# A hybrid decoder step on one core: a router with split logits, a gather over full rows, and residual rows computed on GpSimd

## The chip, the core and the metric

The kernel runs as one program on one core of a Trainium2 chip. The metric is the device time of the whole program in microseconds; the median of three runs before the change is 1612.77 us (1612.44 to 1612.82).

## What is computed

One inference step of a two-layer decoder over 264 token rows (256 of a prompt, 8 samples) of width 1024. Layer 0 is a gated DeltaNet with a dense SwiGLU, layer 1 a short convolution with a mixture of eight experts. Each sublayer ends in a LayerNorm of ALPHA * x + sublayer(x). The change lies between the end of layer 1's token mixer and the start of its experts:

```python
hp = layer_norm(ALPHA * hp + mp, ln_g[i, 0], ln_b[i, 0])
...
def moe_swiglu(x, w_router, w_gu, w_down):
    logits = (x @ w_router).astype(jnp.float32)
    top_v, top_i = lax.top_k(logits, TOP_K)
    gates = jax.nn.softmax(top_v, axis=-1)
    combine = jnp.einsum('...k,...ke->...e', gates, jax.nn.one_hot(top_i, N_EXPERTS, dtype=jnp.float32))
    y = jnp.zeros_like(x)
    for e in range(N_EXPERTS):
        y = y + swiglu(x, w_gu[e], w_down[e]) * combine[..., e:e + 1].astype(x.dtype)
    return y
...
hp = layer_norm(ALPHA * hp + fp, ln_g[i, 1], ln_b[i, 1])
```

## The kernel before

The program is written engine by engine: each engine has one block with its own instructions in the order in which they run, and semaphores tie the blocks together. Nothing is reordered.

**Weights.** All weights pass through SBUF in slots of 1 MB (128 x 2048 float32). SyncE loads a slot into one of seven `raw` buffers; ScalarE writes its upper part, rounded to float32r, into one of three `high` buffers (`split_high`); VectorE writes the rest, raw minus high, over the raw slot (`split_low`, output `low`). TensorE multiplies the high part of the weights with the high and the low part of the activations, then the low part of the weights with the high part. `slot_used` counts finished slots and gives the buffers back: `split_high` of a slot waits until the slot three places earlier is used.

**End of the token mixer.** Slots SCO0 to MOE0-1 (four slots, `i` = 0 to 3) are the mixer's output projection (`dense_slot`, 48 matmuls of 264 columns into two banks). After each slot VectorE adds the two banks to the residual `xres` (`add_residual`, counted by `res_ready`), which is held with the 1024 features on partitions, in eight tiles `k`.

**Router.** `row_tiles(k)` transposes two of these feature tiles into token rows in PSUM, for three token tiles `tt` (128, 128 and 8 rows); one half of the width lies in banks 4 to 6, the other in banks 0, 1 and 7. VectorE takes mean and variance of the rows from PSUM (`row_stats`, `bn_aggr`), ScalarE writes the normalised rows `xn`. The router's logits are 24 small matmuls (three token tiles by eight `k`, eight columns each) into bank 2, and VectorE corrects them by mean and variance. Then VectorE ranks the logits and selects two experts per token (`sel`), TensorE counts seats (the products with `upper` and `ones` into bank 5), VectorE makes `onehot` (token to seat in expert 0) and the row numbers `row_i` of each token in a DRAM table `tok`. `keep_dense(count, b)` issues matmuls of 512 columns whose result nobody reads.

**First expert and table.** TensorE gathers expert 0's tokens by matmuls of `xn` with `onehot` (two halves of four feature tiles `d`, three token tiles each, the third over 8 rows), VectorE scales and shifts them (`normed`, output `xf`), ScalarE rounds them (`xgh`), VectorE takes the rest (`low_half`, output `xgl`). GpSimd meanwhile scatters all rows `xn` into `tok` by six indirect DMAs; later experts read their rows from there. VectorE also computes the softmax gates, and the residual rows of the last LayerNorm, `acc` = ALPHA * (xn * gamma + beta), three token tiles with two instructions each.

**Experts.** Eight jobs of 42 slots follow. In the first unit of a job TensorE uses four slots for gate and up (two each, `u` = 0), then four more for `u` = 1, and so on. VectorE's program order is that of its block: the low splits of the loop, from slot MOE0+3 on, stand behind the gates and `acc`.

## Time and profile before

| what | value |
|---|---|
| median of three runs | 1612.77 us |
| profiled execution, own time | 1612.64 us |
| its span, first to last instruction | 1610.9 us |
| TensorE busy | 1564.9 us, 97% of the span |
| VectorE busy | 1288.0 us, 80% |
| ScalarE busy | 1052.2 us, 65% |
| GpSimd busy | 103.9 us, 6% |
| mean granted TensorE clock | 0.989 |

Times within the profile are microseconds from the start of the span. The profiled execution takes 1.7 us more than its span, and lies 0.13 us under the median. PE is TensorE's matmuls, DVE is VectorE, ACT is ScalarE and POOL is GpSimd; L345 is line 345 of the program. A matmul of float32 operands appears as two in the trace. The idle time in brackets at the end of a row is that of the engine just before the row, with the instruction that ended it.

### The profile page before, as it was taken

What the parts mean: (1) busy time and instruction counts of PE and PEld (TensorE: products, weight loads), DVE (VectorE), ACT (ScalarE), POOL (GpSimd) and SP (SyncE); (2) the same over time, 40 slices, a digit from 0 to 9 for tenths busy, and PEclk for the clock granted to TensorE, in tenths of its full rate; (3) what the DMA queues carried; (4) which work ended last, traced back from release to release, by engine and by line L of the source; (5) the groups of instructions that cost most, each with busy time, mean ns of one, the idle gap of its engine ahead of it and who ended that gap; (6) DMA issues with size and microseconds to landing.
All of it is one profiled execution on the core that took longest, in us unless ns stands there. A gap on an engine that the chain in (4) does not pass through costs nothing.

```text
span 1610.9 us, 23679 instructions
## 1 busy us (share of the span) xinstructions
PE 1564.9 (97%) x8965; PEld 1356.3 (84%) x8965; DVE 1288.0 (80%) x1295; ACT 1052.2 (65%) x963; POOL 103.9 (6%) x155
## 2 busy tenths in 40 slices
PE   8899999999999999999999999999999999999995
PEld 7799989999999997888888888888888888888883
DVE  5786545688546768889889889889889889889897
ACT  5984334676325455777777777778778778777772
POOL 3105000011000011000000000000000000003100
PEclk9999999999999999999999999999999999999998
DMA  9747604598555547999999999999999999999991
GB/s 280 232 134 260 242 2 154 167 289 312 187 164 183 184 132 268 379 372 364 383 369 363 383 370 364 382 370 364 382 369 366 382 368 366 382 368 364 391 397 48
DMA packets 227446, 476.66 MB, mean 296 GB/s; under 512 B 9692, under 2 KB 69100, under 8 KB 227081
## 3 DMA queue, kind: packets, MB, share of 16 engines
q1 hardware_dynamic: 216040, 435.66, 75.6%
q0 software_dynamic: 11344, 40.12, 7.4%
q8 instruction: 45, 0.74, 0.2%
q14 instruction: 17, 0.14, 0.0%
HBM read 449.74 MB, written 26.24 MB: 295 GB/s over the span
## 4 chain that ended last, share of the span: by engine, by line
PE 90%; ACT 5%; DVE 3%; issue 1%; DMA 0%; DVEq 0%; SPq 0%; ACTq 0%
PE bank L2085 13%; PE bank L2082 13%; PE bank L2081 13%; PE bank L2110 13%; PE bank L385 10%; PE bank L2116 6%; PE bank L391 5%; PE bank L1956 2%; PE bank L2093 2%; PE bank L1784 1%; PE bank L1805 1%; PE bank L1961 1%; ACT high L345 1%; PE bank L1802 1%; PE bank L396 1%
## 5 line engine op out<-in xcount | busy, mean ns | idle before, releaser
L350 DVE TENSOR_TENSOR low<-raw,high 128x2048 fp32r<-128x2048 f32 x405 | 923.3, 2290 | 170.5 <-ACT high L345 170.0
L345 ACT ACTIVATE high<-raw 128x2048 fp32r<-128x2048 f32 x405 | 775.1, 1917 | 320.0 <-PE bank L2085 105.3
L2081 PE MATMUL bank<-high,xgh 128*128 128x512 f32 x896 | 359.9, 402 | 0.6 <-DVE xgl L1518 0.6
L2082 PE MATMUL bank<-high,xgl 128*128 128x512 f32 x896 | 356.2, 398 | 0.0
L2085 PE MATMUL bank<-low,xgh 128*128 128x512 f32 x896 | 247.5, 398 | 3.4 <-DVE low L350 3.4
L2085 PEld LDWEIGHTS bank<-low,xgh 128*128 128x128 f32 x896 | 168.8, 189 | 47.5 <-DVE low L350 7.0
L2081 PEld LDWEIGHTS bank<-high,xgh 128*128 128x128 f32 x896 | 169.3, 189 | 39.4 <-issue 1.0
L2082 PEld LDWEIGHTS bank<-high,xgl 128*128 128x128 f32 x896 | 169.3, 189 | 38.9
L385 PE MATMUL bank<-xhb,high 128*128 128x266 f32 (+1 forms) x752 | 158.6, 292 | 3.6 <-ACT tail_nat L874 2.2
L385 PE MATMUL bank<-xlb,high 128*128 128x266 f32 (+1 forms) x752 | 155.4, 288 | 0.0
L2110 PE MATMUL bank<-high,hth 128*128 128x512 f32 x448 | 140.6, 395 | 0.0
L2110 PE MATMUL bank<-high,htl 128*128 128x512 f32 x448 | 138.8, 391 | 0.0
L385 PEld LDWEIGHTS bank<-xhb,high 128*128 128x128 f32 x752 | 119.4, 192 | 6.1 <-ACT tail_nat L874 2.4
L2116 PE MATMUL bank<-low,hth 128*128 128x512 f32 x448 | 120.0, 390 | 0.0
L385 PEld LDWEIGHTS bank<-xlb,high 128*128 128x128 f32 x752 | 119.1, 192 | 0.0
L391 PE MATMUL bank<-xhb,low 128*128 128x266 f32 (+1 forms) x752 | 100.6, 286 | 0.0
L2110 PEld LDWEIGHTS bank<-high,htl 128*128 128x128 f32 x448 | 84.1, 188 | 18.9
L2116 PEld LDWEIGHTS bank<-low,hth 128*128 128x128 f32 x448 | 84.1, 188 | 18.3
L2110 PEld LDWEIGHTS bank<-high,hth 128*128 128x128 f32 x448 | 82.9, 188 | 17.1
L391 PEld LDWEIGHTS bank<-xhb,low 128*128 128x128 f32 x752 | 96.1, 189 | 0.1
L985 ACT ACTIVATE sgx<-bank 128x512 f32<-128x512 f32 x56 | 33.6, 599 | 42.5 <-PE bank L2085 42.4
L666 POOL TENSOR_TENSOR flag<-flag 128x1 f32<-128x1 f32 x1 | 1.2, 1176 | 863.5 <-DMA tok<-ysb 863.5
(412 smaller groups left out, 1599.8 us busy)
## 6 DMA issues: line engine op xcount, KB each, us to landing
raw<-in_moe_w_gu_dram SPq DMA_DIRECT2D x224, 1024.0 KB, 5.4
raw<-in_moe_w_down_dram SPq DMA_DIRECT2D x112, 1024.0 KB, 5.2
raw<-in_ffn_w_gu_dram SPq DMA_DIRECT2D x22, 1024.0 KB, 5.4
raw<-in_gdn_w_in_dram SPq DMA_DIRECT2D x16, 1024.0 KB, 11.5
tok<-zeros POOLq DMA_DIRECT2D x26, 512.0 KB, 18.1
raw<-in_sc_w_in_dram SPq DMA_DIRECT2D x12, 1024.0 KB, 5.1
raw<-in_ffn_w_down_dram SPq DMA_DIRECT2D x11, 1024.0 KB, 4.9
s<-in_state_gdn_S_dram POOLq DMA_DIRECT2D x8, 512.0 KB, 7.1
```

Of the source, the lines that this page charges most:

```text
L345: eng.activation(high[:, n % SPLIT, :], raw[:, n % RAW, :], ACT.Copy).then_inc(high_ready, 1)
L350: eng.tensor_tensor(low[:, n % RAW, :], raw[:, n % RAW, :], high[:, n % SPLIT, :].bitcast(F32), ALU.subtract).then_inc(low_ready, 1)
L385: pe.matmul(out[t], wh[:, k, f[t]], act_[:, k, :], start=k == 0 and act_ is act_h, stop=False)
L391: last = pe.matmul(out[t], wl[:, k, f[t]], act_h[:, k, :], start=False, stop=k == KT - 1)
L985: act.activation(sgx[:, u % 2, :], bank[2 * (u % 2)][:, :], ACT.Silu).then_inc(sgx_ready, 1)
L1956: pe.matmul(bank[d][:, 0:N], wh[:, k, 128 * d:128 * d + 128], act_[:, f + k, :], start=f + k == 0 and act_ is hh, stop=False)
L2081: pe.matmul(out, xgh[:, 4 * kh + k, :], wh[:, k, :], start=kh + k == 0, stop=False)
L2082: pe.matmul(out, xgl[:, 4 * kh + k, :], wh[:, k, :], start=False, stop=False)
L2085: last = pe.matmul(out, xgh[:, 4 * kh + k, :], wl[:, k, :], start=False, stop=kh == 1 and k == 3)
L2093: last = pe.transpose(bank[6 + u % 2][:, 128 * q:128 * q + 128], hx[:, u % 2, 128 * q:128 * q + 128], idn)
L2110: pe.matmul(bank[4 + g][:, :], src[:, u % 2, hs], wh[:, k, 512 * g:512 * g + 512], start=u + kh + k == 0 and src is hth, stop=False)
L2116: last = pe.matmul(bank[4 + g][:, :], hth[:, u % 2, hs], wl[:, k, 512 * g:512 * g + 512], start=False, stop=u == UNITS - 1 and kh + k == 2)
```

## The change

Five edits are made together.

The logits are computed in two parts: tiles `k` 0 to 3 ahead of the last dense slot, into bank 3, from where VectorE copies them to `part_a`; tiles 4 to 7 after the last `row_tiles`, into bank 2, with two fillers ahead of them, two within, and 13 behind. The last dense slot works bank by bank (`turn`), and the third `row_tiles` stands between its two banks. Two VectorE instructions add the parts.

The gather takes 128 rows in all three token tiles; rows beyond 8 of the third are zero.

The residual rows `acc` are computed by GpSimd behind the scatters, from `vec2_g` and `vec2_b` that GpSimd multiplies by ALPHA earlier.

The gates stand behind the second half of expert 0's tokens and behind the low split of slot MOE0+2.

The statistics are taken over quarters of the width.

```diff
-            if between is None:
+            if between is None and turn is None:
...
             for t in range(2):
+                if t and turn is not None:
+                    turn()
                 for k in range(KT):
                     pe.matmul(out[t], wh[:, k, f[t]], act_h[:, k, :], start=k == 0, stop=False)
                     pe.matmul(out[t], wh[:, k, f[t]], act_l[:, k, :], start=False, stop=False)
...
+            pool.wait_ge(vec_in, 64)
+            step(pool.tensor_scalar(vec2_g[:, :], vec2_g[:, :], ALPHA, None, ALU.mult))
+            step(pool.tensor_scalar(vec2_b[:, :], vec2_b[:, :], ALPHA, None, ALU.mult))
...
+            step.wait()
+            for tt in range(3):
+                step(pool.tensor_tensor(acc[:, tt, :], xn[:, tt, :], vec2_g[:, :], ALU.mult))
+            step.wait()
+            for tt in range(3):
+                pool.tensor_tensor(acc[:, tt, :], acc[:, tt, :], vec2_b[:, :], ALU.add).then_inc(acc_ready, 1)
+            pool.wait_ge(acc_ready, 3)
             pool.wait_ge(scattered, 96)
...
-            def row_stats(h):
+            def row_stats(q):
                 for tt in range(3):
                     p = 128 if tt < 2 else NS
-                    dve.wait_ge(xn_psum, 3 * h + tt + 1)
-                    step(dve.bn_stats(stats[0:p, tt, h, :], bank[row_bank(tt, h)][0:p, :]))
+                    dve.wait_ge(xn_psum, 3 * q + tt + 1)
+                    step(dve.bn_stats(quarters[0:p, tt, q, :], bank[row_bank(tt, q // 2)][0:p, 256 * (q % 2):256 * (q % 2) + 256]))
...
                 if n == SCO0 + 2:
-                    row_stats(0)
+                    dve.wait_ge(logit_psum, 2)
+                    step(dve.tensor_copy(part_a[:, 0:2, :], bank[3][:, 0:16].rearrange("p (t e) -> p t e", t=2)))
+                    dve.tensor_copy(part_a[0:NS, 2, :], bank[3][0:NS, 16:24]).then_inc(part_ready, 1)
+                    dve.wait_ge(scaled, 2 * KT)
+                    for q in range(3):
+                        row_stats(q)
             dve.wait_ge(const_ready, 8)
-            row_stats(1)
+            row_stats(3)
...
-            dve.wait_ge(logit_psum, 1)
+            dve.wait_ge(part_ready, 1)
+            dve.wait_ge(logit_psum, 3)
+            step(dve.tensor_tensor(part_a[:, 0:2, :], part_a[:, 0:2, :], bank[2][:, 0:16].rearrange("p (t e) -> p t e", t=2), ALU.add))
+            step(dve.tensor_tensor(part_a[0:NS, 2, :], part_a[0:NS, 2, :], bank[2][0:NS, 16:24], ALU.add))
...
             low_half(0, 0)
+            normed(0, 1)
+            low_half(0, 1)
+            split_low(dve, MOE0 + SPLIT - 1)
             dve.wait_ge(ex_ready, 1)
...
-            normed(0, 1)
-            low_half(0, 1)
-            split_low(dve, MOE0 + SPLIT - 1)
-            dve.wait_ge(xn_ready, 6)
-            dve.wait_ge(vec_in, 64)
-            for tt in range(3):
-                step(dve.scalar_tensor_tensor(acc[:, tt, :], xn[:, tt, :], ALPHA, vec2_g[:, :], ALU.mult, ALU.mult))
-            step.wait()
-            for tt in range(3):
-                step(dve.scalar_tensor_tensor(acc[:, tt, :], vec2_b[:, :], ALPHA, acc[:, tt, :], ALU.mult, ALU.add))
...
+            def logit_sums(b, first, end):
+                for tt in range(3):
+                    n_tok = 128 if tt < 2 else NS
+                    for k in range(first, end):
+                        last = pe.matmul(bank[b][0:n_tok, 8 * tt:8 * tt + 8], xres[:, k, 128 * tt:128 * tt + n_tok],
+                                         gbw[:, k, 0, :], start=k == first, stop=k == end - 1)
+                    if b == 2 and tt == 0:
+                        keep_dense(2, 3)
+                return last
...
+            def third_tiles():
+                pe.wait_ge(part_ready, 1)
+                pe.wait_ge(res_ready, 22)
+                row_tiles(4)
...
                     row_tiles(2)
-                dense_slot(pe, n, 2 * (i % 2), yh, yl, y_arrives if i == 0 else None)
-            pe.wait_ge(res_ready, 22)
-            row_tiles(4)
+                    logit_sums(3, 0, 4).then_inc(logit_psum, 1)
+                dense_slot(pe, n, 2 * (i % 2), yh, yl, y_arrives if i == 0 else None, turn=third_tiles if i == 3 else None)
             pe.wait_ge(res_ready, 24)
             row_tiles(6)
...
             pe.wait_ge(high_ready, MOE0 + 1)
-            keep_dense(7, 3)
+            keep_dense(2, 3)
+            logit_sums(2, 4, KT).then_inc(logit_psum, 1)
+            keep_dense(13, 3)
...
-                        n_tok = 128 if tt < 2 else NS
-                        last = pe.matmul(heads(2 + g)[:, d % 4, :], xn[0:n_tok, tt, 128 * d:128 * d + 128], onehot[0:n_tok, tt, :],
+                        last = pe.matmul(heads(2 + g)[:, d % 4, :], xn[:, tt, 128 * d:128 * d + 128], onehot[:, tt, :],
                                          start=tt == 0, stop=tt == 2)
```

TensorE from the end of the last dense slot to the first seat product, before the change (line 1991 is `row_tiles`, 2022 the logits, 2030 the fillers):

```order
L1991 MATMUL bank<-ident,xres 128x128 [waits res_ready]
L1991 MATMUL bank<-ident,xres 128x128 x3
L1991 MATMUL bank<-ident,xres 8x128 x2
L1991 MATMUL bank<-ident,xres 128x128 [waits res_ready]
L1991 MATMUL bank<-ident,xres 128x128 x3
L1991 MATMUL bank<-ident,xres 8x128 x2
L2022 MATMUL bank<-gbw,xres 128x8 x16
L2022 MATMUL bank<-gbw,xres 8x8 x8
L2030 MATMUL bank<-high 128x512 [waits high_ready]
L2030 MATMUL bank<-high 128x512 x6
L2037 MATMUL bank<-sel,upper 128x32 [waits sel_ready,xn_ready]
```

The same place with the change (2007 is `row_tiles`, 2015 the logits, 2025 the fillers; the first row is the slot's last):

```order
L409 MATMUL bank<-yh,low 128x264 x8
L2007 MATMUL bank<-ident,xres 128x128 [waits res_ready]
L2007 MATMUL bank<-ident,xres 128x128 x3
L2007 MATMUL bank<-ident,xres 8x128 x2
L2025 MATMUL bank<-high 128x512 [waits high_ready]
L2025 MATMUL bank<-high 128x512
L2015 MATMUL bank<-gbw,xres 128x8 x4
L2025 MATMUL bank<-high 128x512 x2
L2015 MATMUL bank<-gbw,xres 128x8 x4
L2015 MATMUL bank<-gbw,xres 8x8 x4
L2025 MATMUL bank<-high 128x512 x13
L2061 MATMUL bank<-sel,upper 128x32 [waits sel_ready,xn_ready]
```

One `row_tiles` and half of the logits have left the stretch behind the slot, and ten fillers have come.

VectorE from the end of the gates to the first low split of the expert loop, before (1512 is `normed`, 1518 `low_half`, 350 `split_low`, 1560 and 1563 `acc`):

```order
L1552 SCALAR_TENSOR_TENSOR gate_bm<-seat_b,gate_ab 128x3 [waits dve_step]
L1553 TENSOR_SCALAR seat_b<-seat_b 128x3
L1512 TENSOR_SCALAR xf<-bank,vecs 128x128 [waits xg_psum]
L1512 TENSOR_SCALAR xf<-bank,vecs 128x128 x3
L1518 TENSOR_TENSOR xgl<-xf,xgh 128x512 [waits xgh_ready]
L350 TENSOR_TENSOR low<-raw,high 128x2048 [waits high_ready]
L1560 SCALAR_TENSOR_TENSOR acc<-xn,vec_g 128x1024 [waits vec_in,xn_ready]
L1560 SCALAR_TENSOR_TENSOR acc<-xn,vec_g 128x1024 x2
L1563 SCALAR_TENSOR_TENSOR acc<-vec_b,acc 128x1024 [waits dve_step]
L1563 SCALAR_TENSOR_TENSOR acc<-vec_b,acc 128x1024 x2
```

VectorE with the change, from the second half's `xgl` to the first rows of the gates (1555 on; 13 more of them follow, then the loop's low splits):

```order
L1540 TENSOR_TENSOR xgl<-xf,xgh 128x512 [waits xgh_ready]
L352 TENSOR_TENSOR low<-raw,high 128x2048 [waits high_ready]
L1555 TENSOR_TENSOR gates<-gates,sel 128x24 [waits ex_ready]
L1557 TENSOR_REDUCE top<-gates 128x3 [waits dve_step]
L1559 TENSOR_SCALAR top<-top 128x3 [waits dve_step]
L1561 RECIPROCAL top<-top 128x3 [waits dve_step]
```

The gates have moved from ahead of the second half to behind the low split, and the six `acc` instructions are gone from VectorE.

GpSimd behind the clearing of `ysb`, with the change (659 is the scatter; before, only rows like the first two stood here, followed by the load of the number of rounds):

```order
L659 DMA tok<-xn,row_i 3328x1024 [waits rows_ready,zero_out,xn_ready,y_sb]
L659 DMA tok<-xn,row_i 3328x1024 x5
L664 TENSOR_TENSOR acc<-xn,vec_g 128x1024 [waits pool_step]
L664 TENSOR_TENSOR acc<-xn,vec_g 128x1024 x2
L667 TENSOR_TENSOR acc<-acc,vec_b 128x1024 [waits pool_step]
L667 TENSOR_TENSOR acc<-acc,vec_b 128x1024 x2
```

Six GpSimd instructions with two SBUF operands each now follow the scatters.

## Rows read from the trace of the kernel before

**Rows 1.** The page: TensorE's busy line, and the chain that ended last, by engine.

```profile
PE 1564.9 (97%) x8965; PEld 1356.3 (84%) x8965; DVE 1288.0 (80%) x1295; ACT 1052.2 (65%) x963; POOL 103.9 (6%) x155
...
PE 90%; ACT 5%; DVE 3%; issue 1%; DMA 0%; DVEq 0%; SPq 0%; ACTq 0%
```

**Rows 2.** Windows: length, busy time (instructions) by engine, PEclk, DMA share, GB/s.

```profile
596.00:602.00 6.00, 6.00 (x41) 4.91 (x40) 3.57 (x18) 5.52 (x8) 0.00 (x0) 0.72 0.03 9
...
620.00:630.00 10.00, 6.60 (x20) 4.93 (x19) 10.00 (x7) 4.55 (x3) 0.00 (x0) 0.70 0.65 242
640.00:660.00 20.00, 20.00 (x90) 16.23 (x90) 17.70 (x11) 14.42 (x9) 0.00 (x0) 1.00 1.01 371
```

**Rows 3.** TensorE's timeline: start, length, line, operands, count, idle before it.

```profile
591.26 0.82 PE L1991 MATMUL bank<-ident,xres 128*128 128x128 f32 x6
592.28 0.87 PE L1991 MATMUL bank<-ident,xres 128*128 128x128 f32 x6 [0.21 <-DVE xres L1268]
593.00 4.12 PE L2022 MATMUL bank<-gbw,xres 128*128 128x8 f32 x48
...
600.14 0.30 PE L2037 MATMUL bank<-sel,upper 128*128 128x32 f32 x2
...
602.13 8.51 PE L2058 MATMUL bank<-onehot,xn 128*128 128x128 f32 x48
610.57 0.50 PE L2081 MATMUL bank<-high,xgh 128*128 128x512 f32 x1
...
614.25 0.50 PE L2081 MATMUL bank<-high,xgh 128*128 128x512 f32 x1 [0.60 <-DVE xgl L1518]
...
625.40 2.08 PE L2085 MATMUL bank<-low,xgh 128*128 128x512 f32 x4 [3.40 <-DVE low L350]
627.28 0.63 PE L2081 MATMUL bank<-high,xgh 128*128 128x512 f32 x1
...
631.66 0.40 PE L2081 MATMUL bank<-high,xgh 128*128 128x512 f32 x1
```

**Rows 4.** VectorE's timeline of the same stretch.

```profile
592.83 1.88 DVE L1419 BATCH_NORM_STATS2 stats<-bank 128x6 f32<-128x512 f32 x3 [0.60 <-PE bank L1991]
...
597.15 0.48 DVE L1454 SCALAR_TENSOR_TENSOR logits<-bank,rstd_n,over 128x8 f32<-128x8 f32 x3 [0.72 <-PE bank L2022]
...
599.49 0.18 DVE L1470 SCALAR_TENSOR_TENSOR sel<-rank,valid 128x24 f32<-128x24 f32 x1
...
606.46 1.37 DVE L1512 TENSOR_SCALAR xf<-bank,vecs 128x128 f32<-128x128 f32 x4 [1.91 <-PE bank L2058]
...
609.13 0.18 DVE L1530 TENSOR_TENSOR gates<-gates,sel 128x24 f32<-128x24 f32 x1
...
611.26 1.36 DVE L1512 TENSOR_SCALAR xf<-bank,vecs 128x128 f32<-128x128 f32 x4
...
613.92 2.28 DVE L350 TENSOR_TENSOR low<-raw,high 128x2048 fp32r<-128x2048 f32 x1
...
623.07 6.69 DVE L350 TENSOR_TENSOR low<-raw,high 128x2048 fp32r<-128x2048 f32 x3
```

**Rows 5.** The logits' line alone, 593.00 to 596.55: matmuls over full token tiles, then PEclk.

```profile
593.00:596.55 3.55, 3.55 (x32) 3.54 (x32) 1.00 0.81 289
```

**Rows 6.** Single lines: count, shortest/middle/longest duration in ns, first and last start.

```profile
L1167 DVE TENSOR_TENSOR TT<-ident,TT x4: 691/692/3500, 139.2 to 146.0; 128x512 f32<-128x512 f32 x4
L574 POOL TENSOR_TENSOR qkv<-qkv,gB x1: 2391/2391/2391, 141.1 to 141.1; 128x1024 f32<-128x1024 f32 x1
L631 POOL TENSOR_SCALAR_AFFINE_SELECT valid<-valid x1: 1522/1522/1522, 573.7 to 573.7; 128x8 f32<-128x8 f32 x1
L652 POOL DMA_INDIRECT tok<-xn,row_i x6: 869/954/1407, 604.9 to 611.7; - x6
```

**Rows 7.** VectorE's timeline at the two places where lines 1167 and 631 lie.

```profile
140.58 3.50 DVE L1167 TENSOR_TENSOR TT<-ident,TT 128x512 f32<-128x512 f32 x1
...
572.89 2.29 DVE L350 TENSOR_TENSOR low<-raw,high 128x2048 fp32r<-128x2048 f32 x1 [0.92 <-ACT high L345]
```

More of the change, by code:

```diff
@@ L240, in hybrid_step @@
         final_ohT = place("final_ohT", [128, N], at=tab_at + 4864)
+        quarters = place("quarters", [128, 3, 4, 6], at=region + 90 * D + 1600)
+        part_a = place("part_a", [128, 3, EX], at=tab_at + 6048)
         seat_b = place("seat_b", [128, 3], at=region + 90 * D + 1536)
@@ L293, in hybrid_step @@
         stail_psum, stail_sb, stail_out = sem("stail_psum"), sem("stail_sb"), sem("stail_out")
-        sgb_psum, nmr_ready, onehot_ready, xf_ready = (
-            sem("sgb_psum"), sem("nmr_ready"), sem("onehot_ready"), sem("xf_ready"))
+        part_ready, nmr_ready, onehot_ready, xf_ready = (
+            sem("part_ready"), sem("nmr_ready"), sem("onehot_ready"), sem("xf_ready"))
         logit_psum, top_ready, ex_ready, sel_ready, rank_psum, tiles_ready, xn_psum, xn_ready = (
@@ L370, in first_slot, with dense_slot @@
             last.then_inc(slot_used, 1)
-        def dense_slot(pe, n, b, act_h, act_l, arrive=None, between=None, half=None):
+        def dense_slot(pe, n, b, act_h, act_l, arrive=None, between=None, half=None, turn=None):
             wh = high[:, n % SPLIT, :].rearrange("p (k f) -> p k f", k=KT)
@@ L397, in dense_slot @@
                     pe.matmul(out[t], wh[:, k, f[t]], act_l[:, k, :], start=False, stop=False)
-                    if k % 3 != 2:
+                    if between is not None and k % 3 != 2:
                         between(t, k - k // 3)
@@ L402, in dense_slot @@
                 for k in range(KT):
-                    if k in (3, 6):
+                    if between is not None and k in (3, 6):
                         between(t, 5 + k // 3)
@@ L1430, in _ @@
                 if n == SCO0 + 1:
[L1431 removed]
+                    dve.wait_ge(logit_psum, 1)
                     step(dve.tensor_copy(sgb[:, :, :], bank[7][:, 0:16].rearrange("p (a e) -> p a e", a=2)))
                 if n == SCO0 + 2:
[L1434 removed]
+                    dve.wait_ge(logit_psum, 2)
[4 more added lines that the diff above has]
+                        row_stats(q)
             dve.wait_ge(const_ready, 8)
[L1436 removed]
+            row_stats(3)
             step.wait()
@@ L1439, in _ @@
                 p = 128 if tt < 2 else NS
-                ins = dve.bn_aggr(moments[0:p, tt, :], stats[0:p, tt, :, :].rearrange("p g s -> p (g s)"))
+                ins = dve.bn_aggr(moments[0:p, tt, :], quarters[0:p, tt, :, :].rearrange("p g s -> p (g s)"))
             ins.then_inc(var_ready, 1)
@@ L1453, in _ @@
                 p = 128 if tt < 2 else NS
-                step(dve.scalar_tensor_tensor(logits[0:p, tt, :], bank[2][0:p, 8 * tt:8 * tt + 8], rstd_n[0:p, tt:tt + 1],
+                step(dve.scalar_tensor_tensor(logits[0:p, tt, :], part_a[0:p, tt, :], rstd_n[0:p, tt:tt + 1],
                                               over[0:p, 0, tt, :], ALU.mult, ALU.add))
@@ L1607, in expert @@
                         p = 128 if tt < 2 else NS
+                        dve.wait_ge(acc_ready, 3)
                         dve.wait_ge(a_in, 48)
@@ L1992, in row_tiles, with keep_dense @@
                                             xres[:, q, 128 * tt:128 * tt + n_tok], idn)
-                    if k % 4 == 2:
-                        last.then_inc(xn_psum, 1)
+                    last.then_inc(xn_psum, 1)
+            def logit_sums(b, first, end):
[7 more added lines that the diff above has]
+                return last
+            def keep_dense(count, b):
+                block = high[:, MOE0 % SPLIT, :]
+                for i in range(count):
+                    pe.matmul(bank[b][:, :], block[:, 0:128], block[:, 512:1024], start=True, stop=True)
+            def third_tiles():
+                pe.wait_ge(part_ready, 1)
+                pe.wait_ge(res_ready, 22)
+                row_tiles(4)
             def y_arrives(k):
@@ L2006, in _ @@
                                          start=k == 0, stop=k == KT - 1)
-                    last.then_inc(sgb_psum, 1)
+                    last.then_inc(logit_psum, 1)
                 if i >= 2:
@@ L2013, in _ @@
                     row_tiles(2)
-                dense_slot(pe, n, 2 * (i % 2), yh, yl, y_arrives if i == 0 else None)
-            pe.wait_ge(res_ready, 22)
-            row_tiles(4)
+                    logit_sums(3, 0, 4).then_inc(logit_psum, 1)
+                dense_slot(pe, n, 2 * (i % 2), yh, yl, y_arrives if i == 0 else None, turn=third_tiles if i == 3 else None)
             pe.wait_ge(res_ready, 24)
             row_tiles(6)
-            for tt in range(3):
-                n_tok = 128 if tt < 2 else NS
-                for k in range(KT):
-                    last = pe.matmul(bank[2][0:n_tok, 8 * tt:8 * tt + 8], xres[:, k, 128 * tt:128 * tt + n_tok], gbw[:, k, 0, :],
-                                     start=k == 0, stop=k == KT - 1)
-            last.then_inc(logit_psum, 1)
-            def keep_dense(count, b):
-                block = high[:, MOE0 % SPLIT, :]
-                for i in range(count):
-                    pe.matmul(bank[b][:, :], block[:, 0:128], block[:, 512:1024], start=True, stop=True)
             pe.wait_ge(high_ready, MOE0 + 1)
-            keep_dense(7, 3)
+            keep_dense(2, 3)
+            logit_sums(2, 4, KT).then_inc(logit_psum, 1)
+            keep_dense(13, 3)
             pe.wait_ge(xn_ready, 3)
```

2 lines of the change are left out of this document (removed).

## The prediction

> **What bounds the kernel now.** I read the page first: TensorE is busy for 97% of the span and holds 90% of the chain that ended last [rows 1]. So only what makes TensorE wait, or run at a lower clock, moves the time. The windows then show where that happens near the change. In the steady expert loop TensorE is busy for all 20 us at clock 1.00, and VectorE for 17.70 of them; around the router and the first expert slots the granted clock averages 0.72 and 0.70 [rows 2], that is, it falls to the lower of its two levels for part of each stretch. TensorE's timeline shows four losses there [rows 3]. The gather takes 8.51 us for 48 matmuls. The second expert slot waits 0.60 us for `xgl`. The fourth waits 3.40 us for a low split, because VectorE was busy with `acc`: that split begins only at 623.07 [rows 4]. And the fifth slot runs at the low clock, 4.38 us from its start at 627.28 to the sixth at 631.66. A slot has 12 matmuls, and six slots four transposes besides, so the steady window's 90 instructions in 20 us [rows 2] are 7.1 slots: 2.81 us each, 0.235 per matmul.
>
> The sum is made against the profiled execution's own 1612.64 us, 0.13 us under the median of 1612.77. A difference of 0.2%, 3.2 us, is about what can be told from no change.
>
> **Last dense slot and logits.** Full-row logit matmuls come every 0.111 us (32 in 3.55 us [rows 5]); all 48 take 4.04 us [rows 3]. Half of them, 2.0 us, now stand ahead of the slot, and six transposes, 0.72 us by their start-to-start time [rows 3], inside it; with 0.2 us for two more switches of shape the slot ends 2.9 us later, at 594.2. The copy to `part_a` is hidden: it follows the previous low split, and the transposes that need it come three microseconds into the slot. Behind the slot TensorE now has nothing to do while VectorE adds the residual, 1.02 us (591.26 to 592.28, formerly covered by transposes [rows 3]); then come transposes 0.72, four fillers 1.0, half the logits 2.0 and switches 0.3 us. The logits end at 599.3, 2.2 us later than 597.1.
>
> Quarters cost VectorE, per instruction, between half of the old 0.63 us (1.88 for three [rows 4]) and all of it; I take 0.36. That shortens the last statistics by 0.8 us. It earns nothing, since VectorE already waited 0.72 us for the logits [rows 4], and these are now later. The two adds cost 0.3 us. From the logits' arrival to the end of `sel` are 2.5 us [rows 4], so `sel` is ready at 602.2. Thirteen fillers of 0.235 us each end at 602.5. The seat product moves from 600.14 to 602.5: **+2.4 us**.
>
> **Gather.** Eight-row matmuls save nothing in themselves; the mean pitch is 0.177 us [rows 3] where full rows run at 0.111 [rows 5]. If the alternation of shapes is the cause, 48 full ones take 5.3 us, **-3.1 us**, half of it for the first half. At least it costs nothing: the upper bound is the old 8.51. I take the full-row pitch. The gather starts at 604.5; its halves are ready at 607.5 (before 606.46) and 610.2.
>
> **Gates.** VectorE's chain of gates, 609.13 to 611.26 [rows 4], no longer stands before the second half. First half: `xf`, ScalarE's rounding and `xgl` take 2.75 us (606.46 to about 609.2), so TensorE's first expert slot starts at 610.3 (before 610.57), the second at 613.2 without a wait (before 614.25): **-1.05 us** so far. The third slot's low split is done at 615.2, needed at 617.9. The gates then run to 617.4.
>
> **Residual rows.** VectorE loses 7 us of `acc` (616.2 to 623.07 [rows 4]). If nothing took their place, the fourth slot's low split would run at 618.5 and be ready by 620.8, just when TensorE wants it. The 3.40 us wait, the slow rest of that slot (1.88 us for four matmuls, 625.40 to 627.28, instead of 0.94) and the slow fifth slot (1.57 us too long) would go: with the other terms the sixth slot starts 7.2 us earlier.
>
> But GpSimd now has six instructions over 1024 columns with two SBUF operands. The one such row, line 574, took 2.39 us, so six take 14.3 us. While it ran, one of four equal VectorE instructions with two SBUF operands, line 1167, took 3.50 instead of 0.69 us [rows 6]; it had begun at 140.58, before GpSimd's at 141.1 [rows 6, 7]. It lost 2.8 us to a GpSimd instruction of 2.39 us. The low split also reads two SBUF operands. The reverse is in the trace too: a GpSimd instruction over 8 columns, line 631, took 1.52 us and ended with the low split of 572.89 to 575.18 [rows 6, 7]. So the engines lock each other out, and 14.3 us of GpSimd replace 7 us of VectorE. The six scatters, 0.87 to 1.41 us each with 0.3 between [rows 6], start at 604.9 + 2.4 = 607.3; two of them meet two-operand VectorE instructions, so they end at 616.1 to 617.2. GpSimd's first product falls on the end of the gates or just behind them.
>
> Three orders follow. (a) The engines take turns from the fourth slot's low split on. That split is done at 621.8, and each later one 4.5 us on (2.39 and the split's own 2.3, less overlap) until GpSimd's six are through: the ninth slot's at 644.2, its matmuls at 645.1. Before, the ninth slot ended at 631.66 + 4 x 2.81 + 0.4 for transposes = 643.3. So +1.85 us, 1614.5. (b) GpSimd keeps its turn for the three products, 617.2 to 624.3, and later for the three sums. The fourth slot's split is done at 626.5, 1.1 us later than before, and the clock falls as before. Three splits run back to back until 630.9; then VectorE turns to a product from PSUM, GpSimd takes its three sums, and the seventh slot's split is done at 640.2, where TensorE wants it at 637.9: 2.3 us more. So +3.4 us, 1616.0. (c) The products fall into the gates, each short two-operand instruction of which then waits for one. Five of the six from 616.1 on end at 628.1, the fourth slot's split at 630.5 instead of 625.35: with the slow clock after it as before +5.3 us, 1617.9. I take (b), the middle one: a VectorE instruction that had begun first still waited for the whole GpSimd instruction.
>
> The Trainium skill ("SBUF — State Buffer", section "Who interferes with whom") says that a VectorE instruction with two SBUF inputs and a GpSimd instruction that reads SBUF exclude each other, and that whichever issues first blocks the other for its whole length. By that rule order (a) would hold, 1614.5; by line 1167, where the earlier one waited, (b).
>
> GpSimd's two products with ALPHA run at 576.5, each at most 2.39 us (line 574 has two SBUF operands, they have one), where TensorE runs dense slots with their splits done a slot ahead: nothing. Zero rows in the gather and the `acc_ready` wait late in the last job cost nothing.
>
> **Sum.** 1612.64 - 7.2 (all gains with the router's +2.4 in them) + 10.6 (lockout in order (b)) = **1616.0 us**.
>
> **Rivals.** *No lockout:* the low splits run as before and the sum is 1612.64 - 7.2 = 1605.4 us, faster. For it: the scatters did not lengthen the low split of 613.92 (2.28 us [rows 4]). Against it: line 1167. It decides if GpSimd's six instructions cost VectorE less than about 7 us in all. *The lockout hits the gates*, order (c): 1617.9 us, up to 1621 if GpSimd's first product comes before the gates begin; it decides if the scatters end before 616. *The clock falls in the router again:* the windows had 0.72 there with 4 us of unbroken logit matmuls [rows 2, 3]. Now fillers break them, but TensorE idles 1 us first. At the low clock six or seven fillers take 0.43 us instead of 0.235, some 1.4 us: 1617.4. *The gather's pitch is not the shapes':* 3 us on top, 1619.
>
> **Chances.** Forecast (orders (a) and (b)) 0.45; gates hit 0.2; clock or gather 0.1; no lockout, or a small one, 0.25. The likeliest case's own range is 1614 to 1617.5. The range is 1605 to 1620 us, from the case without lockout to the gates' case; it leaves out little more than one in ten. Faster by over 0.2% (under 1609.5): 0.24. Within 0.2%: 0.29, mainly order (a). Slower (over 1616.0): 0.47.
>
> **What would show it.** Gather of 48 in 5.3 us; second expert slot near 613.2; six GpSimd rows of 2.4 us or longer; low splits of 4 us and more between 617 and 643, or VectorE rows of the gates that last microseconds; a TensorE wait for a low split at about 621. The prediction is wrong if low splits stay at 2.29 us while GpSimd's products run, or if they take turns without TensorE losing its clock and less is lost than in (a).

## The result, and the profile after

The changed kernel takes 1622.20 us (median of 5 runs, 1620.38 to 1623.61), the kernel before 1612.82 us (median of 5, 1612.44 to 1616.17): a ratio of 1.0053, 95% interval 1.0043 to 1.0064, 0.53% slower. That is 8.5 us by the ratio and 9.4 us by the medians. The forecast was 1616.0 us, 3.2 us above the 1612.77 of before, with a range up to 1620: the sign was right, the loss two and a half to three times as large as forecast, and the time 2.2 us beyond the range.

Single executions of one kernel differ by several us (27 of the kernel before lie between 1609.54 and 1615.70). The profiled execution of the changed kernel took 1623.14 us with a span of 1620.8; it ran 2.0 us late well ahead of the change (ScalarE's 39th high split starts at 382.28, against 380.34 before). So about 2.0 us are taken off when a start in it is set against one of before. The five executions took 2.3 to 2.9 us more than their spans, where those of the kernel before take 1.7 to 1.8; some 0.8 us of the loss lies outside the span, and why stays open.

The page's busy line, which answers to the first of [rows 1]:

```profile
PE 1564.9 (97%) x8975; PEld 1358.7 (84%) x8975; DVE 1296.2 (80%) x1299; ACT 1052.0 (65%) x963; POOL 124.2 (8%) x163
```

TensorE is busy for 1564.9 us, to the tenth what it was; the span is 9.9 us longer. So all that was lost within the span is idle time of TensorE. VectorE shows more work than before, 8.2 us, although six instructions of 7 us in all have left it.

TensorE's timeline, as [rows 3]; the last three rows are the fourth slot's low part and the starts of the fifth and sixth slot:

```profile
597.20 0.87 PE L2007 MATMUL bank<-ident,xres 128*128 128x128 f32 x6 [0.86 <-DVE xres L1282]
...
599.73 1.23 PE L2015 MATMUL bank<-gbw,xres 128*128 128x8 f32 x16
600.89 3.25 PE L2025 MATMUL bank<-high 128*128 128x512 f32 x13
604.02 0.38 PE L2061 MATMUL bank<-sel,upper 128*128 128x32 f32 x2
...
606.10 5.62 PE L2081 MATMUL bank<-onehot,xn 128*128 128x128 f32 x48
612.08 0.50 PE L2104 MATMUL bank<-high,xgh 128*128 128x512 f32 x1 [0.36 <-DVE xgl L1540]
...
614.99 0.40 PE L2104 MATMUL bank<-high,xgh 128*128 128x512 f32 x1
...
635.63 2.08 PE L2108 MATMUL bank<-low,xgh 128*128 128x512 f32 x4 [12.99 <-DVE low L352]
637.50 0.63 PE L2104 MATMUL bank<-high,xgh 128*128 128x512 f32 x1
...
641.39 0.40 PE L2104 MATMUL bank<-high,xgh 128*128 128x512 f32 x1
```

Up to the second slot there is a gain: the gather is 2.9 us shorter, the second slot no longer waits. Then the fourth slot waits 12.99 us for its low split, where it was 3.40 [rows 3]; no later slot in this stretch waits. VectorE's timeline (as [rows 4]) shows why it is late:

```profile
614.44 2.28 DVE L352 TENSOR_TENSOR low<-raw,high 128x2048 fp32r<-128x2048 f32 x1
616.64 0.17 DVE L1555 TENSOR_TENSOR gates<-gates,sel 128x24 f32<-128x24 f32 x1
616.85 0.18 DVE L1557 TENSOR_REDUCE top<-gates 128x3 f32<-128x24 f32 x1
617.06 7.53 DVE L1559 TENSOR_SCALAR top<-top 128x3 f32<-128x3 f32 x1
624.63 0.18 DVE L1561 RECIPROCAL top<-top 128x3 f32<-128x3 f32 x1
624.84 2.18 DVE L1563 TENSOR_TENSOR gates<-gates,top 128x24 f32<-128x24 f32 x1
626.95 0.17 DVE L1566 TENSOR_TENSOR first_at<-first_at,row_f 128x24 f32<-128x24 f32 x1
627.04 2.32 DVE L1566 TENSOR_TENSOR last_at<-last_at,row_f 128x24 f32<-128x24 f32 x1
629.39 2.26 DVE L1570 TENSOR_TENSOR first_at<-first_at,gates 128x24 f32<-128x24 f32 x1
...
633.28 6.70 DVE L352 TENSOR_TENSOR low<-raw,high 128x2048 fp32r<-128x2048 f32 x3 [0.90 <-issue]
```

and GpSimd's timeline what it met (the last scatter, three products, three sums):

```profile
615.65 1.81 POOL L659 DMA_INDIRECT tok<-xn,row_i  x1 [0.30 <-issue]
617.49 7.08 POOL L664 TENSOR_TENSOR acc<-xn,vec_g 128x1024 f32<-128x1024 f32 x3
624.64 6.97 POOL L667 TENSOR_TENSOR acc<-acc,vec_b 128x1024 f32<-128x1024 f32 x3
```

A maximum over three elements per partition, 0.17 us elsewhere, lasts 7.53 us and ends with the third product. Three more gate instructions last 2.18 to 2.32 us, one for each sum. GpSimd is not held up at all: its six take 2.33 to 2.40 us each, back to back. The gates, 2.1 us before, take 15.8 us, and all low splits of the expert loop stand behind them on VectorE.

The windows (as [rows 2]) show the clock: 1.00 through the router, where it had fallen before, and then the lower level for most of the time in and after the long wait.

```profile
600.00:612.00 12.00, 11.69 (x88) 10.20 (x87) 8.70 (x44) 6.22 (x9) 2.55 (x3) 1.00 0.19 76
...
620.00:630.00 10.00, 2.64 (x12) 1.79 (x10) 9.90 (x6) 3.10 (x2) 9.92 (x5) 0.81 0.76 299
630.00:640.00 10.00, 4.37 (x11) 3.50 (x12) 9.04 (x11) 1.92 (x1) 1.61 (x1) 0.51 0.08 12
```

### The profile page after: what moved, and what is told of

It is laid out like the page before. It is cut to its first block, busy times and chain, and to the rows that moved or that the text cites. A ratio compares the mean times of both kernels' runs of the same rounds, so it can differ in the third digit from the quotient of the medians.

```text
span 1620.8 us, 23712 instructions
## 1 busy us (share of the span) xinstructions
PE 1564.9 (97%) x8975; PEld 1358.7 (84%) x8975; DVE 1296.2 (80%) x1299; ACT 1052.0 (65%) x963; POOL 124.2 (8%) x163
## 4 chain that ended last, share of the span: by engine, by line
PE 90%; ACT 5%; DVE 3%; issue 1%; DMA 0%; DVEq 0%; SPq 0%; ACTq 0%
PE bank L2108 13%; PE bank L2105 13%; PE bank L2104 13%; PE bank L2133 12%; PE bank L387 11%; PE bank L2139 6%; PE bank L393 5%; PE bank L1972 2%; PE bank L2116 2%; PE bank L1800 1%; PE bank L1821 1%; PE bank L1977 1%; PE bank L1818 1%; ACT high L347 1%; PE bank L400 1%
```

## The experiments

All were timed in five rounds beside the kernel before, with 5 to 11 executions each. The last column is the ratio less one, times 1612.8 us; differences below are taken from it, and each is uncertain by 2 to 3 us, so that the rows carry the argument and the times their sum.

| kernel | median, us | ratio to before (95%) | us |
|---|---|---|---|
| the change | 1622.20 | 1.0053 (1.0043 to 1.0064) | +8.5 |
| six GpSimd operations spread | 1608.70 | 0.9975 (0.9966 to 0.9984) | -4.0 |
| three sums spread | 1617.07 | 1.0021 (1.0012 to 1.0030) | +3.4 |
| `acc` back on VectorE | 1613.46 | 1.0009 (1.0000 to 1.0018) | +1.5 |
| products one by one | 1620.95 | 1.0044 (1.0030 to 1.0058) | +7.1 |
| maximum with two operands | 1622.73 | 1.0064 (1.0052 to 1.0076) | +10.3 |
| memsets in place of the six | 1609.96 | 0.9984 (0.9973 to 0.9994) | -2.6 |
| gates ahead again | 1619.44 | 1.0046 (1.0032 to 1.0060) | +7.4 |
| before, with `acc` on GpSimd | 1616.13 | 1.0024 (1.0014 to 1.0034) | +3.9 |
| before, with the full gather | 1612.11 | 0.9997 (0.9988 to 1.0005) | -0.5 |
| six spread, old router | 1607.09 | 0.9964 (0.9951 to 0.9978) | -5.8 |
| old router, `acc` spread on VectorE | 1604.67 | 0.9947 (0.9934 to 0.9961) | -8.5 |

### The six GpSimd operations spread over later slots

```diff
             for tt in range(3):
+                pool.wait_ge(slot_used, MOE0 + 14 + 6 * tt)
                 step(pool.tensor_tensor(acc[:, tt, :], xn[:, tt, :], vec2_g[:, :], ALU.mult))
             step.wait()
             for tt in range(3):
+                pool.wait_ge(slot_used, MOE0 + 32 + 6 * tt)
```

> The change with GpSimd's six acc instructions held back: each waits for a count of used slots, the first for expert slot 14, then one every six slots. Theory 1: one GpSimd instruction at a time costs VectorE up to 2.4 us, which the low splits' lead over TensorE (about 3 us) absorbs; the gates run in 2.1 us, the 13 us wait is gone, and the time is 1605 to 1608 us. Rival (gates' place or router): as the change, 1619 or more. If each of the six still costs TensorE its full 2.4 us: 1605 + 14 = 1619.

The same five edits, and the same six instructions later: 1608.70 us, faster than before. VectorE's rows for the maximum and the low splits, then TensorE's for the fourth slot's low part:

```profile
613.65 0.17 DVE L1561 TENSOR_SCALAR top<-top 128x3 f32<-128x3 f32 x1
...
617.27 6.70 DVE L352 TENSOR_TENSOR low<-raw,high 128x2048 fp32r<-128x2048 f32 x3 [1.87 <-issue]
```

```profile
619.62 1.21 PE L2110 MATMUL bank<-low,xgh 128*128 128x512 f32 x4 [0.37 <-DVE low L352]
```

The median lies just above the expected range. So 12.5 us (8.5 + 4.0) of the change's time hang on where these six stand. At their new places the engines hold each other for one instruction at a time: GpSimd's first product is 3.59 us long, and the low split of VectorE that starts at 651.62 takes 3.90 us in place of 2.28.

```profile
649.79 3.59 POOL L665 TENSOR_TENSOR acc<-xn,vec_g 128x1024 f32<-128x1024 f32 x1 [35.74 <-PE bank L2110]
```

TensorE does not wait for the first four of the six. It waits twice for a low split behind the last two sums (718.30 and 737.20), where the first job turns into the second and VectorE also makes the next expert's `xf` and `xgl`:

```profile
733.11 1.20 PE L2110 MATMUL bank<-low,xgh 128*128 128x512 f32 x4 [0.56 <-DVE low L352]
742.52 1.20 PE L2110 MATMUL bank<-low,xgh 128*128 128x512 f32 x4 [0.72 <-DVE low L352]
```

### The sums alone spread

The edit is the second added line above without the first.

> The changed kernel with the three sums alone moved to later expert slots (the three products stay right behind the scatters). The maximum of the gates should still be held for about 7.5 us; the three operations behind it that took 2.18, 2.32 and 2.26 us in the changed kernel should take about 0.2 us each, so that the second group of low splits starts some 6.2 us earlier. Theory (both trios lie in full on the path that sets the end, the products with 7.4 us and the sums with 6.2): 1622.2 - 6.2 = 1616.0 us, 1615 to 1617.5. Rival (the products alone cost all of the 13.5 us, because the sums are made up for by VectorE's idle time later on): 1621 to 1623. Rival (the products cost little by themselves): under 1612.

VectorE's row of the maximum stays (7.54 us), the three that waited for sums fall to 0.18 us each, and the time is between the two: the products cost 7.4 us (3.4 + 4.0), the sums 5.1 (8.5 - 3.4). TensorE's wait is 6.76 us:

```profile
626.28 2.08 PE L2109 MATMUL bank<-low,xgh 128*128 128x512 f32 x4 [6.76 <-DVE low L352]
```

The theory's 1615 to 1617.5 holds; the two rivals fall.

### The residual rows back on VectorE

The prescaling and the six are taken from GpSimd, and the six old `acc` instructions stand behind the gates on VectorE.

> The change with the residual rows acc back on VectorE, behind the gates and ahead of the loop's low splits; all else as in the change. Theory 1 (GpSimd's six two-operand instructions lock VectorE out): every VectorE instruction of the gates has its usual 0.15 to 0.25 us again, the fourth expert slot's low split starts about 2.1 (gates) + 7 (acc) us after the third's end, about as late as before the change, and the time is 1612.5 to 1615 us. Rival (the loss comes from the new place of the gates, or from the longer router): still 1619 us or more.

1613.46 us, as expected: the four other edits together give nothing while the 7 us of `acc` stay ahead of the loop's low splits. These begin at 623.38, where they began at 623.07 [rows 4]; the slots ahead of them come earlier, so TensorE waits 5.36 us at the fourth in place of 3.40.

### Each product waits for the one before

```diff
-            step.wait()
             for tt in range(3):
+                step.wait()
                 step(pool.tensor_tensor(acc[:, tt, :], xn[:, tt, :], vec2_g[:, :], ALU.mult))
```

> The changed kernel with one edit: each of GpSimd's three products waits for the one before it to be done (a semaphore wait ahead of each), as the first sum already waits for the last product. Open is why the three products held one VectorE operation for all of their 7 us, while between the sums one operation got in at each turn. Theory A (products that GpSimd has lined up without a wait keep the right of way; a wait between two of them gives it to VectorE): the maximum of the gates is held for one product, 2.2 to 2.9 us, the next two-operand operations of the gates for one product or sum each, and low splits take turns with what is left of the sums: the three low splits end at about 638.5 on the changed kernel's scale in place of 640, so about 1621 us, 1619.5 to 1622.5. Theory B (what is held in front of a first group stays held whatever stands between its operations): the row of the maximum stays at 7.0 to 7.9 us and the time at 1622 to 1623.

VectorE's rows of the gates that last longer than 0.2 us, and the low splits:

```profile
615.09 2.87 DVE L1559 TENSOR_SCALAR top<-top 128x3 f32<-128x3 f32 x1
...
618.21 2.25 DVE L1563 TENSOR_TENSOR gates<-gates,top 128x24 f32<-128x24 f32 x1
...
620.68 2.21 DVE L1570 TENSOR_TENSOR first_at<-first_at,gates 128x24 f32<-128x24 f32 x1
...
623.20 2.08 DVE L1574 SCALAR_TENSOR_TENSOR seat_b<-most,row_f 128x3 f32<-128x3 f32 x1
625.32 2.26 DVE L1577 SCALAR_TENSOR_TENSOR gate_bm<-seat_b,gate_ab 128x3 f32<-128x3 f32 x1
...
627.58 8.84 DVE L352 TENSOR_TENSOR low<-raw,high 128x2048 fp32r<-128x2048 f32 x3
```

With 0.08 us between two products the maximum is held for one of them, not three: theory A. Five instructions of the gates pay for one GpSimd instruction each, the first low split for the sixth. The time is inside what was expected, 1.4 us under the change by the ratios, which their intervals do not separate. Whichever instruction pays, the whole 14 us are paid as long as VectorE's queue is full of work that excludes GpSimd's.

### The maximum as an operation of two operands

```diff
-            step(dve.tensor_scalar(top[:, :], top[:, :], 1e-30, None, ALU.max))
+            step(dve.scalar_tensor_tensor(top[:, :], top[:, :], 1e-30, top[:, :], ALU.max, ALU.max))
```

> The changed kernel with one instruction in another form: the gates' maximum with 1e-30, on three elements for each partition, as an operation of two operands of SBUF in place of a tensor_scalar of one (7.53 us in the changed kernel, where it waits for three GpSimd products). Theory A (the one-operand form is what waits for all three products, and a two-operand form gets in between two of them, as the gates' later operations do between the sums): its row is about 2.3 us, the later gate operations take the other turns, the six GpSimd operations still end at about 631.6, and with them the gates: 1621.5 to 1622.5 us. Theory B (three products in a row let nothing in, whatever the form): the row stays at 7.0 to 7.7 us, 1622 us. The time tells nothing here, the rows do; a time under 1620 would speak against both.

VectorE's row:

```profile
614.70 7.53 DVE L1559 SCALAR_TENSOR_TENSOR top<-top 128x3 f32<-128x3 f32 x1
```

Theory B: the form does not matter, three products without a wait between them let neither form in.

### Memsets in place of the six

Six memsets of `acc` stand in for GpSimd's products and sums; the residual rows of the last LayerNorm are left out of the result.

```diff
-                step(pool.tensor_tensor(acc[:, tt, :], xn[:, tt, :], vec2_g[:, :], ALU.mult))
+                step(pool.memset(acc[:, tt, :], 0.0))
...
-                pool.tensor_tensor(acc[:, tt, :], acc[:, tt, :], vec2_b[:, :], ALU.add).then_inc(acc_ready, 1)
+                pool.memset(acc[:, tt, :], 0.0).then_inc(acc_ready, 1)
```

VectorE's maximum and the instruction behind it, then GpSimd's memsets:

```profile
615.36 3.19 DVE L1559 TENSOR_SCALAR top<-top 128x3 f32<-128x3 f32 x1
...
618.79 0.18 DVE L1563 TENSOR_TENSOR gates<-gates,top 128x24 f32<-128x24 f32 x1
```

```profile
615.76 2.76 POOL L664 MEMSET acc<- 128x1024 f32 x3
618.58 2.77 POOL L667 MEMSET acc<- 128x1024 f32 x3
```

The two-operand instructions of the gates run at 0.18 us beside the second three memsets, where sums had held them for 2.2 us: it is GpSimd's reads that hold them. The one-operand maximum waits even for writes. The time, 1609.96 us, is 1 us above the upper end that the theory gave and inside the 1609 to 1612 of its rival, that any GpSimd work locks VectorE out. The rows decide against that rival, since the second three memsets hold none of the two-operand instructions. The 3.0 us by which the maximum is held delay the low splits, and TensorE waits 2.41 us at the fourth slot where the spread kernel waits 0.37.

### The gates ahead again

The second half's `xf` and `xgl` and the low split go back behind the gates, as before the change; all else stays.

> The change with the gates back ahead of the second half of expert 0's tokens; acc stays on GpSimd. Theory 1: the products now meet the low splits of the first expert slots instead of the gates, the three products in a row hold up the fourth slot's split, the sums a later one; low splits of 4 us and more in the trace, time 1613.5 to 1618 us. Rival (the gates' place is the cause): no VectorE instruction lasts longer than usual and the time is 1609 or less.

VectorE's second `xgl` and the low splits, then GpSimd's six:

```profile
613.76 7.99 DVE L1540 TENSOR_TENSOR xgl<-xf,xgh 128x512 fp32r<-128x512 f32 x1 [0.69 <-ACT xgh L982]
621.68 15.46 DVE L352 TENSOR_TENSOR low<-raw,high 128x2048 fp32r<-128x2048 f32 x4
```

```profile
614.25 6.95 POOL L664 TENSOR_TENSOR acc<-xn,vec_g 128x1024 f32<-128x1024 f32 x3
621.28 11.51 POOL L667 TENSOR_TENSOR acc<-acc,vec_b 128x1024 f32<-128x1024 f32 x3
```

Slower than expected (1618.0 was the upper end), and it showed what had been overlooked: the three products hold whatever VectorE has next, here `xgl`, for which the second expert slot waits 8.94 us. The sums then take turns with the low splits, 4.4 us each. The order of the gates decides who waits, not whether.

### The kernel before with `acc` on GpSimd alone

> The kernel before with one edit of the change, the six acc operations on GpSimd right behind the scatters, with the two prescaled rows; gates, gather and router as before. Theory (three products in a row hold whatever VectorE has next, the sums take turns): scatters end at about 612.5 in the run before, so the products take 612.6 to 619.6; the gates (609.1 to 611.3) are done by then, and the operation that is held is the second xgl, which stands at 613.3 and would end at about 620.2 in place of 613.9; then four low splits and three sums in turns, 15.5 us as in the experiment with the gates ahead, to 635.7 in place of 629.8: 1618.8 us, 1617.5 to 1621. Rival (the damage came from the gates behind the splits and not from GpSimd): 1606 to 1609, since 7 us leave VectorE.

This edit alone costs 3.9 us (1616.13 us), less than the 1617.5 expected at least. The rows are those forecast: `xgl` held for 6.77 us, the low splits and sums in turns for 15.50.

```profile
612.18 6.77 DVE L1528 TENSOR_TENSOR xgl<-xf,xgh 128x512 fp32r<-128x512 f32 x1 [0.70 <-ACT xgh L978]
618.87 15.50 DVE L350 TENSOR_TENSOR low<-raw,high 128x2048 fp32r<-128x2048 f32 x4
```

What the estimate left out is on TensorE: it waits 6.67 us at the second slot, which then runs at the lower clock (4.73 us), and 0.65 at the fifth; but the 3.40 us at the fourth are gone, and the fifth slot runs at the full clock, 3.74 us with its wait in place of 4.38.

### The kernel before with the full gather alone

> The kernel before with one edit of the change, the gather over 128 rows in all tiles. In the run before the 48 gather matmuls took 8.51 us; in the changed kernel 5.62. The kernel before is bound here by VectorE: after the gather come xf (1.37), xgl (0.69), the gates (2.1), xf, xgl, one low split (2.28), the six acc operations (7.0) and three low splits (6.7), for which the fifth expert slot waits. With a gather that is 3 us shorter the first xf starts at about 605.0 and not 606.46, since it waits for the first half of the gather alone, and all behind it moves by the same 1.5 us. Theory (the gather's gain is the half of it that VectorE waits for): 1611.4 us, 1610.9 to 1612. Rival (the whole 3 us arrive): 1609.8. Rival (gather hidden by the low splits): 1612.9, as before.

```profile
602.47 5.62 PE L2057 MATMUL bank<-onehot,xn 128*128 128x128 f32 x48
```

The gather is 2.9 us shorter, the time 0.5 us, with an interval that holds no change as well as the expected 1.5; the median lies just above the expected range. VectorE starts its second `xf` at 610.19 against 611.26 [rows 4], and the wait of the fourth slot is 3.40 us as before: what the gather gives, VectorE's queue takes for the most part. In the profiled execution, the fastest of the eleven (1610.57 us), TensorE's clock is back earlier behind that wait, and the sixth slot starts 2.0 us sooner than before; the median does not show that.

### The spread operations with the router of before

The logits in one part, seven fillers and statistics by halves come back; the rest is the spread kernel.

> The kernel with the six GpSimd operations spread over later expert slots (1608.7 us), with the router and its statistics as in the kernel before: logits in one part, no fillers ahead, statistics by halves. Gather over 128 rows and gates behind the splits stay. Theory (the split router costs the 1.8 us by which its seat product came later): 1606.9 us, 1606.0 to 1608.0. Rival (the router's lateness is hidden, or its fillers pay for themselves by the clock further on): 1608.7 or more. The second low splits should again be followed by no wait of TensorE over 2 us up to the sixth expert slot.

1607.09 us: the split router costs 1.8 us (5.8 - 4.0), as its later seat product had said; the times alone would allow -1 to +4.

### The residual rows on VectorE, spread

The kernel of the last experiment without any GpSimd arithmetic: the six `acc` instructions stand on VectorE behind low splits of the first expert, whose code is written out once ahead of the loop.

```diff
+                    if first and i in (9, 12, 15):
+                        tt = (i - 9) // 3
+                        step(dve.scalar_tensor_tensor(acc[:, tt, :], xn[:, tt, :], ALPHA, vec2_g[:, :], ALU.mult, ALU.mult))
+                    if first and i in (18, 21, 24):
+                        tt = (i - 18) // 3
+                        step.wait()
+                        dve.scalar_tensor_tensor(acc[:, tt, :], vec2_b[:, :], ALPHA, acc[:, tt, :], ALU.mult, ALU.add).then_inc(acc_ready, 1)
```

> The kernel of 1607.1 us (router of before, gather over 128 rows, gates behind the splits, GpSimd's six operations spread), with the six residual operations back on VectorE, one behind every third low split of the first expert, whose code is written out ahead of the loop for that; no prescaled rows and no GpSimd arithmetic is left. A VectorE operation is 1.17 us; in each unit of six slots (17.15 us) VectorE has about 2.5 us in which it waits for ScalarE's high splits or works below its pace, and two of the six fall into a unit. Theory (VectorE has room for them later; the GpSimd form gave back some 1.6 us of its gain by holding a low split for 2.4 us each): 1605.5 us, 1604.5 to 1607. Rival (the room is as good for one 2.4 us hold as for two of 1.17): 1607.1, as with GpSimd. Rival (VectorE is the bound there after all, or the code written out once more costs): 1609 to 1613.

1604.67 us, the fastest of all, 0.53% under the kernel before (0.39 to 0.66%). VectorE's rows in the loop:

```profile
649.13 1.22 DVE L1597 SCALAR_TENSOR_TENSOR acc<-xn,vec_g 128x1024 f32<-128x1024 f32 x1
650.26 0.68 DVE L1579 TENSOR_TENSOR hx<-sgx,bank 128x512 f32<-128x512 f32 x1
650.86 6.69 DVE L350 TENSOR_TENSOR low<-raw,high 128x2048 fp32r<-128x2048 f32 x3
```

The low splits keep their 2.2 us each. The 7 us of `acc` cost nothing there: from the ninth slot's low part to the last slot's, TensorE takes 943.71 us (632.28 to 1575.99), and 943.71 us in the kernel before (642.37 to 1586.08). The six GpSimd holds, even spread, had cost 2.7 us (8.5 - 5.8) by the times, whose intervals overlap; the same stretch takes 945.55 us in the last experiment's kernel (635.20 to 1580.75), 1.8 us more.

## Why the prediction was wrong, step by step

**Last dense slot, logits, quarters: right.** With 2.0 us taken off, the slot ends at 594.3 (forecast 594.2), the logits 1.8 us later (forecast 2.2) and the seat product 1.9 us later (forecast 2.4); six quarters take 2.06 us, 0.34 each (forecast 0.36). The run with the old router gives 1.8 us for it. **The clock in the router: right**, the rival falls: 1.00 from 600 to 612.

**Gather: right.** 5.62 us (forecast 5.3), 2.9 us less (forecast 3.1). By the forecast's own terms its halves are ready at about 607.2 and 609.8, where it writes 607.5 and 610.2; the slip is small.

**Gates behind, second slot: right.** The second slot starts at 614.99, less 2.0 is 613.0 (forecast 613.2), without a wait.

**The gains without lockout: right in size.** The fastest run has all of them but the split router: -8.5, with the router's 1.8 it is -6.7 us; the forecast was -7.2. (That kernel still has the 7 us of `acc` on VectorE, where they cost nothing.)

**The lockout: the mechanism right, its price wrong.** This is the step that failed: the choice of order (b), "GpSimd keeps its turn for the three products" against the fourth slot's low split, priced at 10.6 us. The runs give 15.2 us (8.5 + 6.7): 7.4 for the products, 5.1 for the sums, and 2.7 that the six cost even when they are spread. The traces, one execution each, give 14.85 in the same order: 8.22, 4.91 and 1.72. They are the differences of the time from the seat product to the last slot's low part: 991.96 us in the change, 987.05 with the sums spread, 978.83 with all six spread and 977.11 with `acc` spread on VectorE.

Order (b) put a wait of 5.7 us at the fourth slot (626.5 - 620.8), the slow clock behind it, and 2.3 us at the seventh slot, for the sums. Measured are 12.99 us at the fourth slot and no wait at the seventh. With 2.0 us for the slow clock (1.87 us in place of 0.94 for the fourth slot's low part, 3.89 in place of 2.81 for the fifth slot) that is 15.0, the whole price. Three things differ from the working.

First, the place. The scatters end at 617.46, less 2.0 is 615.5, where the forecast had 616.1 to 617.2, and the gates begin at 616.64, less 2.0 is 614.6. "On the end of the gates or just behind them" should have been "on their third instruction". The rival for this, order (c), stood at 0.2.

Second, the price of (c) was too low also. It let the gates pay for five operations and the low split start at once; measured, all six passed ahead of the splits, and the fourth slot's split is done at 635.5, less 2.0 is 633.5, against the 630.5 of (c). About half of these 3.0 us is that the sixth went ahead too: where each product was made to wait, the gates did pay one by one, as (c) has it, and the split was done at 632.0, in an execution that does not run late. The other half is that, with one instruction held for all three products, the last gates and 0.90 us of idle time still stood between the sixth operation and the split. (The 5.3 us written for (c) should be 5.15 by its own 630.5 and 625.35.)

Third, "the engines take turns" and "GpSimd keeps its turn" are both true, one for the sums, one for the products. A semaphore wait between the products makes the difference there (2.87 us in place of 7.53). The sums have no such wait between them and let VectorE in all the same; why is open. They differ from the products in working in place and in the semaphore that they count, and neither was tested.

The products and sums delay VectorE by whole instructions of GpSimd, 2.18 to 2.32 us for each sum, and the memsets do so for the one-operand maximum alone. The Trainium skill agrees with both ("SBUF — State Buffer", section "Who interferes with whom"): a VectorE instruction with two SBUF inputs contends with a GpSimd instruction that reads SBUF and not with one that only writes it, while a `tensor_scalar` can enter a mode in which it contends with GpSimd for the whole shared pair of read and write ports. The rule of the Trainium skill in that section, that whoever issues first gets the pair for the whole instruction, does not agree with these records: when the second and third product began (619.86 and 622.23), the maximum (617.06) had long been waiting, and they went ahead of it. By that rule the forecast had order (a), 1614.5; here the measurement decides. Even the first product began 0.43 us behind the maximum, which takes 0.17 us in all where no product follows; line 1167 had shown the same.

**The rivals.** No lockout (1605.4) is refuted, and so is the gather's pitch. Of the signs named ahead, the long gate rows and the six long GpSimd rows came, and the wait for a low split at about 621 did (it begins at 622.6, less 2.0 is 620.6); a low split of 4 us did not, since the gates had taken all six turns.

## What to carry to other kernels

Work moved to an idle engine is free only if its instructions do not exclude those of the engine that feeds the critical one: where they do, price each such instruction at its full length on the other engine's queue, and then ask what stands behind the one that will be held. Spread work thinly where the busy engine has room, in place of one block behind a hand-over: spread over the first job GpSimd's six cost nothing until the last two met the change of jobs. Here VectorE itself, 80% busy, took 7 us for nothing once they were placed between low splits. An exclusion that is known from one pair of rows says little on who wins when a row of instructions meets a queue; that takes a run.

## What the runs showed of the hardware that was not expected

- Three GpSimd instructions lined up without a wait held one VectorE instruction of three elements per partition for 7.53 us, in the one-operand and in the two-operand form; 0.08 us between them cut that to 2.87 us.
- GpSimd memsets hold a one-operand `tensor_scalar` (3.19 us) but not two-operand instructions (0.18 us); reductions and reciprocals (0.18 us) were held by neither.
- GpSimd's `tensor_scalar` over 1024 columns took 2.81 us, longer than its two-operand product (2.33 to 2.40 us); the forecast had taken the latter as its bound.

```profile
578.51 2.81 POOL L646 TENSOR_SCALAR vec_g<-vec_g 128x1024 f32<-128x1024 f32 x1
```
